# The u product's tiles in another order, with 21 taps of a depthwise convolution run during it

## The chip, the cores and the metric

The kernel runs on one core of a Trainium2 chip. The metric is the device time of one execution in microseconds (us); of several runs the median is taken. The core has five engines with their own instruction queues: PE (TensorE, matrix products into the eight banks of PSUM), DVE (VectorE, elementwise), ACT (ScalarE, activations and copies), POOL (GpSimd) and SP (SyncE, which here issues the loads of weights). Each executes its queue in order; engines wait for each other on semaphores.

## The reference

Two layers of a hybrid backbone over 384 tokens (128 of context, 256 latent) with 1024 features, in fp32. What matters here is the mixer half of a layer:

```python
h = modulate(x, p['norm1'], sh1, sc1)
q, k, v, u, gates = jnp.split(h @ p['w_in'], SPLITS, axis=-1)
q = rms_norm(q.reshape(B, L, N_HEADS, HEAD_DIM), p['q_norm'])
k = rms_norm(k.reshape(B, L, N_KV_HEADS, HEAD_DIM), p['k_norm'])
attn = attend(q, k, v) @ p['w_attn_proj']
a, b = jnp.split(u, 2, axis=-1)
y = a * jax.nn.sigmoid(b)
y = depthwise_conv(y, dw_w, taps=31) + dw_b
conv = jax.nn.silu(layer_norm(y, cln_g, cln_b)) @ p['w_conv_proj']
x = x + g1 * ((g_attn * attn + g_conv * conv) @ p['w_out'])
```

u has 1024 columns: 512 signal columns (a) and 512 gate columns (b). Behind the mixer stands a mixture of 16 experts in each layer.

## The kernel before, in words

Data are held transposed, features on the 128 partitions and the 384 tokens along the free dimension. A "tile" of a product is 128 of its output features for all tokens, in one PSUM bank.

**Around the change, in order, for each layer.** PE computes qkv (nine tiles, banks 4 to 6), then the u product, then the transposes of q and k (L777, L783), then twelve attention units, then the sums for the layer norm over the conv output (L843), and further products.

**The u product** has eight tiles, 0 to 3 signal and 4 to 7 gate; tile 4 + i gates tile i. It is a split product (`wide_split`): h and the weights are each cut into an upper and a lower part, and each of the 8 steps over the inner dimension issues three matmuls of 128x384, at L752 (upper weights, upper h), L753 (upper weights, lower h) and L754 (lower weights, upper h): 24 matmuls a tile. The tiles' banks are written in a table, `("u", [0, 1, 2, 3] * 2)`, by tile number: 0 and 4 share bank 0, 1 and 5 bank 1, 2 and 6 bank 2, 3 and 7 bank 3. `begin(b, n)` makes PE wait until the bank's former tile was taken out. Two tiles share a chunk of weights: tiles 0 and 1 chunk 0, 2 and 3 chunk 1, and so on.

**VectorE** writes the lower parts of h (L1484, tensor `h_lo`, which lies over the memory of `conv` and `csq`) and of the weights (L1488), then does the root-mean-square norms of q and k and their rotary part (L1492 to L1523), then zeroes the margins of `ub` (L1528 to L1530). Only then does it copy the signal tiles 0 to 3 out of PSUM into `ub` (L1534, L1535), each copy freeing the tile's bank, and multiply each by its sigmoid gate (L1539, L1541). ScalarE makes the sigmoids from gate tiles 4 to 7 in turn (L1115), which frees their banks.

**The taps.** The depthwise convolution is 31 taps for each of four channel tiles, 124 DVE instructions a layer (`tap`, L1549 for the first tap of a channel tile, L1552 for the others), each of 414 columns, each adding into `conv`. They run tap by tap over the four channel tiles, so that each waits for the instruction four before it. VectorE does ten or eleven of them in each of the twelve attention units, behind that unit's softmax steps (`soft_b(i)`, `soft_a(i + 1)`: L1568 to L1586).

**Attention.** In unit i PE issues the scores of unit i + 1 (L798), a filler, the transposes of the probabilities of unit i (L808, which waits for VectorE's last softmax step), a second filler, and the product with v (L823). Fillers are tiles of the gate product (L731) and rows of the adaLN product (L682); at unit 7 the latter passes through L693, L1151 and L1457 (`mod_out`).

**Loads.** SP loads weights in chunks of 1 MB, in a fixed order, into six ring slots (L467). Before each load it waits until the last product of the chunk six places before is done; for the u chunks these are tiles 1, 3, 5 and 7.

**Memory.** `conv` and `csq` (the square of conv, written by ScalarE after attention at L1175) lie beside each other; `qT` holds the transposed q, written by ScalarE after the u product.

Of the kernel before, what the change touches and what calls it, by code (L numbers as in the profile page):

```python
# [79 lines left out]
assert len(FILLERS) == 2 * UNITS  # L80

MOD2_AT = FILLERS.index(("ada2", 4)) // 2


def attention_uses():
# [55 lines left out]
def build(nc, A):  # L141
    USES, INIT, MOE_AT, PER = bank_table()
    ctx = ExitStack()
    with ctx:
# [48 lines left out]
        place = over("place", "hT", 0, [P, NT, ROWS])  # L193

        h_hi = over("h_hi", "nat", 0, [P, KD, T])
        h_lo = over("h_lo", "conv", 0, [P, KD, T])
        u_hi = [over(f"u_hi{c}", "mix", c * SLOT, [P, SLOT]) for c in range(3)]
        u_hi.append(over("u_hi3", "probs", 0, [P, SLOT]))
        assert start_of["mix"] >= start_of["conv"] + KD * T * 4 and start_of["mixtmp"] >= start_of["probs"] + SLOT * 4
# [360 lines left out]
        def _(pe):  # L560
# [103 lines left out]
            with pe.Fori(0, DEPTH) as l:  # L664
# [67 lines left out]
                                         start=(k == 0), stop=(k == k_tiles - 1))  # L732
                    last.then_inc(full[b], 1)

                def wide_split(stage, m, k_tiles, per_chunk, hi, lo):

                    c = m // per_chunk
                    if stage == "u":
                        weights_hi, split, n_split = u_hi[c][:], u_split, l * KC + (c + 1)
                    else:  # L740
                        q = SPLIT.index((stage, c))
                        weights_hi, split, n_split = w_hi[:, q % 3, :], w_split, l * len(SPLIT) + (q + 1)
                    if m % per_chunk == 0:
                        pe.wait_ge(split, n_split)
                    b, n = use(stage, m, l)
                    begin(b, n)
                    w = per_chunk * P
                    lower = w_lo[CHUNK_AT[stage, m // per_chunk, 0] % SLOTS]
                    for k in range(k_tiles):
                        o = k * w + (m % per_chunk) * P  # L750
                        upper = weights_hi[:, o:o + P]
                        pe.matmul(ps[:, b, 0:T], upper, hi[:, k, 0:T], start=(k == 0), stop=False)  # L752
                        pe.matmul(ps[:, b, 0:T], upper, lo[:, k, 0:T], start=False, stop=False)  # L753
                        last = pe.matmul(ps[:, b, 0:T], lower[:, o:o + P], hi[:, k, 0:T], start=False, stop=(k == k_tiles - 1))  # L754
                    last.then_inc(full[b], 1)

                pe.wait_ge(h_split, l * KD + KD)
                for m in range(2 * KC):
                    wide_split("u", m, KD, 2, h_hi, h_lo)

                def filler(j):
                    kind, q = FILLERS[j]
# [91 lines left out]
                    wide("aproj", m, KC, 4, lambda k: attnT[:, k, :])  # L854
                pe.wait_ge(conv_split, l * KC + KC)
                for m in range(KD):
                    wide_split("cproj", m, KC, 4, conv_hi, conv_lo)
                pe.wait_ge(merged_split, l * KD + KD)
                for m in range(KD):
                    wide_split("out", m, KD, 2, merged_hi, merged_lo)  # L860

                rms_sum("rms2", l, l * 2 + 1)
                b, n = use("logitsT", 0, l)
# [477 lines left out]
        def _(dve):  # L1341
# [98 lines left out]
            with dve.Fori(0, DEPTH) as l:  # L1440
# [40 lines left out]

                for k in range(KD):
                    dve.wait_ge(h_hi_r, l * KD + (k + 1))
                    dve.tensor_tensor(h_lo[:, k, :], hT[:, k, :], h_hi[:, k, :].bitcast(F32), ALU.subtract).then_inc(h_split, 1)  # L1484
                for c in range(KC):
                    s = CHUNK_AT["u", c, 0] % SLOTS
                    dve.wait_ge(u_hi_r, l * KC + (c + 1))
# [40 lines left out]
                dve.memset(ub[:, :, 0:PAD], 0.0)  # L1528
                dve.memset(ub[:, :, PAD + TC:SEG + PAD], 0.0)
                link(dve.memset(ub[:, :, SEG + PAD + TL:UW], 0.0))  # L1530
                for i in range(KC):
                    b, n = use("u", i, l)
                    dve.wait_ge(full[b], n + 1)
                    dve.tensor_copy(ub[:, i, PAD:PAD + TC], ps[:, b, 0:TC])  # L1534
                    ready(dve.tensor_copy(ub[:, i, SEG + PAD:SEG + PAD + TL], ps[:, b, TC:T]), freed[b], n + 1)  # L1535
                for i in range(KC):
                    b, n = use("u", KC + i, l)
                    dve.wait_ge(freed[b], n + 1)
                    dve.tensor_tensor(ub[:, i, PAD:PAD + TC], ub[:, i, PAD:PAD + TC], sig[:, i % 2, 0:TC], ALU.mult)  # L1539
                    u0 = SEG + PAD  # L1540
                    ready(dve.tensor_tensor(ub[:, i, u0:u0 + TL], ub[:, i, u0:u0 + TL], sig[:, i % 2, TC:T], ALU.mult),  # L1541
                          usig_used, l * KC + (i + 1))

                def tap(n):
                    j, i = n // KC, n % KC
                    src = ub[:, i, j:j + CO]
                    w = dw[:, n:n + 1]
                    if j == 0:
                        dve.tensor_scalar(conv[:, i, :], src, w, par[:, 64 + i:65 + i], ALU.mult, ALU.add).then_inc(tapped, 1)  # L1549
                    else:  # L1550
                        dve.wait_ge(tapped, l * (CK * KC) + (n - KC + 1))
                        dve.scalar_tensor_tensor(conv[:, i, :], src, w, conv[:, i, :], ALU.mult, ALU.add).then_inc(tapped, 1)  # L1552


                def soft_a(i):
                    bk, p = i // 4, i % 4
# [30 lines left out]
                    last.then_inc(p_r, 1)  # L1587

                soft_a(0)
                taps = 0  # L1590
                for i in range(UNITS):
                    soft_b(i)
                    if i + 1 < UNITS:
                        soft_a(i + 1)
                    if i == MOD2_AT:
                        mod_out("mod2", 0, 1)
                    until = CK * KC * (i + 1) // UNITS
                    for n_tap in range(taps, until):
                        tap(n_tap)
                    taps = until  # L1600
# [263 lines left out]
```

## Time and profile before

| What | us |
| --- | --- |
| median of 3 runs | 1336.65 |
| lowest and highest of them | 1334.93 and 1337.78 |
| the profiled execution's own time | 1339.47 |
| its span, from the first instruction to the last | 1337.9 |
| mean granted clock of PE in it | 0.934 |

Times in the profile count from the start of the span. A row of a timeline gives the start, the duration, the engine, the line of the kernel, the operation, what is written and read, how many instructions are merged in it, and in brackets how long the engine had been idle before and what ended that. PEclk is the granted clock of TensorE as a share of 2.4 GHz; it is granted at 1.00 or 0.50 (1.2 GHz), and values between are stretches with both. The first layer takes roughly the first half of the span, the second the rest; the u product runs from 75.5 to 111 us and from 715 to 750 us.

### The profile page before, as it was taken

How to read it: one execution, taken by the hardware profiler on the slowest of the kernel's cores; microseconds unless marked ns; L12 is line 12 of the kernel's file. 1: busy time of each engine (PE TensorE's matmuls, PEld its weight loads, DVE VectorE, ACT ScalarE, POOL GpSimd, SP SyncE). 2: the span in 40 equal slices, each digit the busy share in tenths (PEclk: the TensorE clock that was granted, in tenths of full speed). 3: DMA queues.
4: the chain of work that ended last, by engine and by line, in shares of the span. 5: the costliest groups of instructions: out<-in, count | busy, mean ns of one | idle time of the engine just before them, and what ended most of it. 6: DMA issues, size and time to landing. Idle time of an engine off the chain costs nothing.

```text
span 1337.9 us, 20644 instructions
## 1 busy us (share of the span) xinstructions
PE 1177.0 (88%) x6196; PEld 752.4 (56%) x6197; DVE 699.9 (52%) x1432; ACT 458.8 (34%) x783; POOL 9.2 (1%) x27
## 2 busy tenths in 40 slices
PE   4899999998579799999789999999959968999983
PEld 1796555588354355555359755557826434455543
DVE  2564877764722234444566388776472333334454
ACT  2424545432331133333252354544232222223323
POOL 0000000000000000000000000000000000000000
PEclk7899999999699899999789999999969989999996
DMA  7733645424546789999783264552362888889951
GB/s 295 238 129 99 247 166 185 154 66 141 210 157 249 259 324 394 394 394 394 288 265 117 89 252 166 176 181 66 118 234 96 314 313 321 326 288 396 395 192 48
DMA packets 140908, 305.55 MB, mean 228 GB/s; under 512 B 7136, under 2 KB 47824, under 8 KB 134672
## 3 DMA queue, kind: packets, MB, share of 16 engines
q1 hardware_dynamic: 138160, 301.62, 62.2%
q10 hardware_dynamic: 2528, 2.50, 0.5%
q8 instruction: 51, 0.84, 0.3%
q14 instruction: 41, 0.34, 0.1%
q0 software_dynamic: 128, 0.26, 0.1%
HBM read 302.53 MB, written 1.84 MB: 227 GB/s over the span
## 4 chain that ended last, share of the span: by engine, by line
PE 78%; DVE 10%; issue 6%; ACT 3%; DMA 3%; ACTq 0%; DVEq 0%; SPq 0%
PE ps L595 14%; PE ps L731 14%; PE ps L628 10%; PE ps L598 6%; PE ps L717 5%; PE ps L752 4%; PE ps L754 3%; PE ps L753 3%; PE ps L916 3%; PE ps L653 3%; PE ps L682 2%; PE ps L654 2%; DMA rbias<-in_router_bias 2%; PE ps L823 2%; PE ps L798 1%
## 5 line engine op out<-in xcount | busy, mean ns | idle before, releaser
L1437 DVE SCALAR_TENSOR_TENSOR nat<-ps,weight,nat 128x512 f32<-128x512 f32 x192 | 132.1, 745 | 144.1 <-PE ps L654 144.1
L731 PE MATMUL ps<-hT,ring 128*128 128x384 f32 x512 | 173.8, 493 | 0.0
L1552 DVE SCALAR_TENSOR_TENSOR conv<-ub,dw,conv 128x414 f32<-128x414 f32 x240 | 136.6, 644 | 0.3
L731 PEld LDWEIGHTS ps<-hT,ring 128*128 128x128 f32 x512 | 95.8, 192 | 66.6 <-issue 7.6
L595 PE MATMUL ps<-ring,xgT 128*64 128x256 f32 x896 | 107.0, 391 | 10.5 <-issue 10.3
L1424 DVE TENSOR_TENSOR orow_lo<-ps,orow_hi 64x512 fp32r<-64x512 f32 (+1 forms) x64 | 44.1, 689 | 115.3 <-ACT orow_hi L1073 114.5
L595 PE MATMUL ps<-second,xgT 128*64 128x256 f32 x832 | 98.3, 389 | 6.9 <-issue 5.5
L595 PEld LDWEIGHTS ps<-ring,xgT 128*64 128x64 f32 x896 | 68.7, 140 | 50.6 <-issue 25.8
L1059 ACT ACT_TABLE_LOAD x32 | 41.1, 1283 | 142.4 <-PE ps L595 92.0
L595 PEld LDWEIGHTS ps<-second,xgT 128*64 128x64 f32 x832 | 63.3, 140 | 44.2 <-issue 19.3
L1073 ACT ACTIVATE orow_hi<-ps 64x512 fp32r<-64x512 f32 (+1 forms) x64 | 37.9, 593 | 100.2 <-PE ps L628 99.6
L628 PE MATMUL ps<-second,hidT 128*64 128x512 f32 (+1 forms) x256 | 68.9, 597 | 2.7 <-issue 2.1
L717 PE MATMUL ps<-ring,hT 128*128 128x256 f32 x288 | 67.3, 399 | 4.5 <-DVE hT L1392 2.4
L628 PE MATMUL ps<-ring,hidT 128*64 128x512 f32 (+1 forms) x256 | 65.4, 597 | 4.1 <-ACT hidT L1062 2.3
L1062 ACT ACTIVATE hidT<-ps 128x256 f32<-128x256 f32 (+1 forms) x32 | 13.4, 418 | 155.8 <-PE ps L613 155.8
L717 PEld LDWEIGHTS ps<-ring,hT 128*128 128x128 f32 x288 | 57.8, 202 | 13.3 <-DVE hT L1392 4.6
L653 PE MATMUL ps<-orow_hi,ownT 64*128 64x512 f32 (+1 forms) x192 | 54.5, 474 | 4.4 <-DVE orow_lo L1424 4.4
L682 PE MATMUL ps<-ring,condT 128*32 128x512 f32 x384 | 53.5, 687 | 4.9 <-DVE mod L1457 4.6
L598 PE MATMUL ps<-second,xgT 128*128 128x512 f32 x96 | 47.5, 652 | 10.8 <-issue 10.8
L1417 DVE TENSOR_TENSOR hid<-silu,ps 128x256 f32<-128x256 f32 (+1 forms) x32 | 14.8, 464 | 78.6 <-PE ps L595 46.0
L752 PE MATMUL ps<-merged_hi,w_hi 128*128 128x384 f32 x128 | 44.4, 347 | 5.1 <-DVE merged_lo L1633 5.1
L654 PE MATMUL ps<-orow_lo,ownT 64*128 64x512 f32 (+1 forms) x192 | 47.5, 407 | 0.0
(262 smaller groups left out, 1882.2 us busy)
## 6 DMA issues: line engine op xcount, KB each, us to landing
ring<-in_w_ada SPq DMA_DIRECT2D x48, 1024.0 KB, 7.4
ring<-in_w_e_gate SPq DMA_DIRECT2D x32, 1024.0 KB, 7.9
ring<-in_w_e_up SPq DMA_DIRECT2D x32, 1024.0 KB, 9.0
ring<-in_w_e_down SPq DMA_DIRECT2D x32, 1024.0 KB, 9.0
second<-in_w_e_gate SPq DMA_DIRECT2D x32, 1024.0 KB, 9.6
second<-in_w_e_up SPq DMA_DIRECT2D x32, 1024.0 KB, 11.4
second<-in_w_e_down SPq DMA_DIRECT2D x32, 1024.0 KB, 11.9
ring<-in_w_in SPq DMA_DIRECT2D x30, 1024.0 KB, 5.7
```

Source lines behind the costliest of these rows:

```text
L595: last = pe.matmul(ps[64 * hh:64 * hh + 64, b, 0:256], xgT[:, k, 0:64], slots[at][:, o:o + 256], start=(k == 0), stop=(k == KD - 1))
L598: last = pe.matmul(ps[:, b, :], xgT[:, k, :], slots[at][:, kk * 512:(kk + 1) * 512], start=(k == 0), stop=(k == KD - 1))
L628: last = pe.matmul(out, rows, slots[4 + part][:, o:o + 512], start=(k == 0), stop=(k == KE - 1))
L653: pe.matmul(ps[:, b, :], ownT[a:z, t * P:(t + 1) * P], orow_hi[a:z, o:o + 512], start=True, stop=False)
L654: pe.matmul(ps[:, b, :], ownT[a:z, t * P:(t + 1) * P], orow_lo[a:z, o:o + 512], start=False, stop=True).then_inc(fs[b], 1)
L682: last = pe.matmul(ps[32 * j:32 * j + 32, b, :], condT[:, k, :], ring[c % SLOTS][:, j * 512:(j + 1) * 512], start=(k == 0), stop=(k == KD ...
L717: last = pe.matmul(ps[:, b, 0:256], hT[:, k, t * P:(t + 1) * P], ring[q % SLOTS][:, k * 256:(k + 1) * 256], start=(k == 0), stop=(k == KD ...
L731: last = pe.matmul(ps[:, b, 0:T], ring[c % SLOTS][:, o:o + P], rhs(k), start=(k == 0), stop=(k == k_tiles - 1))
L752: pe.matmul(ps[:, b, 0:T], upper, hi[:, k, 0:T], start=(k == 0), stop=False)
L1424: dve.tensor_tensor(orow_lo[a:z, o:o + 512], ps[a:z, 5 + h, :], orow_hi[a:z, o:o + 512].bitcast(F32), ALU.subtract).then_inc(fr[5 + h], 1)
L1437: dve.scalar_tensor_tensor(sums, ps[:, b, :], weight[:, t, bass.ds(at, 1)], sums, ALU.mult, ALU.add).then_inc(fr[b], 1)
L1552: dve.scalar_tensor_tensor(conv[:, i, :], src, w, conv[:, i, :], ALU.mult, ALU.add).then_inc(tapped, 1)
```

## The change

The u product takes its tiles in the order 0, 1, 4, 5, 2, 3, 6, 7. VectorE still begins with the copies of tiles 0 and 1 where it began before, behind the q and k chain; then it gates both, and does 21 taps of channel tiles 0 and 1 in three lots of seven, with the copy of tile 2 behind the first lot, that of tile 3 behind the second, the gate of tile 2 behind the third, and then the gate of tile 3. The other 103 taps are spread over the twelve attention units. A tap waits for the former tap of its channel tile by a table of places; among the early taps, and for the first twenty in attention, that is the instruction two before it. So that `conv` is free to be written, `h_lo` becomes eight tiles of 384 columns, four over `csq` and four over `qT`. The banks' table, the qkv product, ScalarE's and SP's programs are as they were.

```diff
+U_ORDER = [0, 1, 4, 5, 2, 3, 6, 7]
...
+TAPS = [(j, i) for j in range(CK) for i in range(KC)]
+EARLY = 7
+N_EARLY = 3 * EARLY
+TAP_ORDER = [t for t in TAPS if t[1] < 2][:N_EARLY]
+TAP_ORDER += [t for t in TAPS if t not in TAP_ORDER]
+TAP_AT = {t: n for n, t in enumerate(TAP_ORDER)}
...
-        h_lo = over("h_lo", "conv", 0, [P, KD, T])
+        h_lo = [over(f"h_lo{k}", "csq" if k < 4 else "qT", k % 4 * T, [P, T]) for k in range(KD)]
...
-                        pe.matmul(ps[:, b, 0:T], upper, lo[:, k, 0:T], start=False, stop=False)
+                        pe.matmul(ps[:, b, 0:T], upper, lower_rhs(k), start=False, stop=False)
...
-                for m in range(2 * KC):
-                    wide_split("u", m, KD, 2, h_hi, h_lo)
+                for m in U_ORDER:
+                    wide_split("u", m, KD, 2, h_hi, lambda k: h_lo[k][:])
...
-                    dve.tensor_tensor(h_lo[:, k, :], hT[:, k, :], h_hi[:, k, :].bitcast(F32), ALU.subtract).then_inc(h_split, 1)
+                    dve.tensor_tensor(h_lo[k][:], hT[:, k, :], h_hi[:, k, :].bitcast(F32), ALU.subtract).then_inc(h_split, 1)
...
-                for i in range(KC):
+                def signal_out(i):
                     b, n = use("u", i, l)
                     dve.wait_ge(full[b], n + 1)
                     dve.tensor_copy(ub[:, i, PAD:PAD + TC], ps[:, b, 0:TC])
                     ready(dve.tensor_copy(ub[:, i, SEG + PAD:SEG + PAD + TL], ps[:, b, TC:T]), freed[b], n + 1)
-                for i in range(KC):
+
+                def signal_gated(i):
                     b, n = use("u", KC + i, l)
...
                 def tap(n):
-                    j, i = n // KC, n % KC
+                    j, i = TAP_ORDER[n]
...
-                        dve.wait_ge(tapped, l * (CK * KC) + (n - KC + 1))
+                        dve.wait_ge(tapped, l * (CK * KC) + (TAP_AT[j - 1, i] + 1))
...
+                signal_out(0)
+                signal_out(1)
+                signal_gated(0)
+                signal_gated(1)
+                for q, after in enumerate((lambda: signal_out(2), lambda: signal_out(3), lambda: signal_gated(2))):
+                    for n_tap in range(q * EARLY, (q + 1) * EARLY):
+                        tap(n_tap)
+                    after()
+                signal_gated(3)
...
-                taps = 0
+                taps = N_EARLY
...
-                    until = CK * KC * (i + 1) // UNITS
+                    until = N_EARLY + (CK * KC - N_EARLY) * (i + 1) // UNITS
```

## Rows read from the trace of the kernel before

**Rows 1.** The page: span, and busy time, share and instructions of each engine.

```profile
span 1337.9 us, 20644 instructions
...
PE 1177.0 (88%) x6196; PEld 752.4 (56%) x6197; DVE 699.9 (52%) x1432; ACT 458.8 (34%) x783; POOL 9.2 (1%) x27
```

**Rows 2.** Windows: length, busy us by engine, PEclk, DMA share, GB/s; u product, attention.

```profile
715.00:753.80 38.80, 36.55 (x215) 35.93 (x213) 20.50 (x47) 8.48 (x16) 1.09 (x2) 1.00 0.39 129
114.20:247.00 132.80, 129.95 (x617) 72.16 (x617) 103.15 (x221) 65.30 (x138) 0.00 (x0) 0.97 0.50 178
753.80:884.80 131.00, 128.19 (x617) 71.55 (x618) 103.16 (x221) 65.35 (x138) 0.00 (x0) 0.99 0.51 180
```

**Rows 3.** Timeline of PE in the second layer's u product.

```profile
715.04 0.53 PE L752 MATMUL ps<-h_hi,u_hi 128*128 128x384 f32 x1
...
733.36 0.44 PE L752 MATMUL ps<-h_hi,u_hi 128*128 128x384 f32 x1 [1.12 <-DVE ub L1535]
...
750.30 1.47 PE L777 MATMUL ps<-ident,qkv 128*128 128x128 f32 x12
```

**Rows 4.** Timeline of DVE in the same stretch.

```profile
717.68 2.15 DVE L1492 TENSOR_REDUCE ss<-qtmp 128x30 f32<-128x1920 f32 x1 [1.21 <-ACT qtmp L1104]
...
732.68 0.29 DVE L1534 COPY ub<-ps 128x128 f32<-128x128 f32 x1
732.89 0.42 DVE L1535 COPY ub<-ps 128x256 f32<-128x256 f32 x1
733.44 0.29 DVE L1534 COPY ub<-ps 128x128 f32<-128x128 f32 x1
...
738.60 0.42 DVE L1541 TENSOR_TENSOR ub<-ub,sig 128x256 f32<-128x256 f32 x1
...
754.40 0.42 DVE L1568 TENSOR_SCALAR probs<-ps 128x256 f32<-128x256 f32 x1 [2.67 <-PE ps L798]
```

**Rows 5.** Waits in the second layer's attention: us in total, times, longest.

```profile
DVE probs L1570 <- PE ps L798: 11.9, 5, 3.2
...
PE ps L682 <- DVE mod L1457: 2.3, 1, 2.3
```

**Rows 6.** Timeline of PE at the start of the first layer's out product.

```profile
293.48 0.68 PE L752 MATMUL ps<-merged_hi,w_hi 128*128 128x384 f32 x1 [2.56 <-DVE merged_lo L1633]
293.96 0.52 PE L753 MATMUL ps<-merged_lo,w_hi 128*128 128x384 f32 x1
294.28 0.52 PE L754 MATMUL ps<-merged_hi,w_lo 128*128 128x384 f32 x1
...
296.52 0.45 PE L752 MATMUL ps<-merged_hi,w_hi 128*128 128x384 f32 x1
```

**Rows 7.** Windows right after two longer idle stretches of PE.

```profile
41.50:47.50 6.00, 5.96 (x14) 4.83 (x15) 3.92 (x12) 6.00 (x14) 0.00 (x0) 0.50 1.10 349
448.90:453.60 4.70, 4.61 (x6) 2.03 (x7) 0.00 (x0) 0.00 (x0) 0.00 (x0) 0.50 0.22 87
```

**Rows 8.** Source L753: the matmuls that stream the lower halves.

```profile
L753 PE MATMUL ps<-h_lo,u_hi x128: 331/331/340, 75.9 to 750.0; 128*128 128x384 f32 x128
...
L753 PE MATMUL ps<-conv_lo,w_hi x64: 334/338/340, 274.1 to 928.1; 128*128 128x384 f32 x64
```

**Rows 9.** Timeline of DVE in attention unit 1, second layer: ten taps.

```profile
768.61 5.69 DVE L1552 SCALAR_TENSOR_TENSOR conv<-ub,dw,conv 128x414 f32<-128x414 f32 x10
```

**Rows 10.** Timeline of SP in the second layer.

```profile
732.41 0.38 SPq L467 DMA_DIRECT2D ring<-in_w_in  x1
```

**Rows 11.** Timeline of PE in attention unit 1, second layer.

```profile
769.04 5.33 PE L731 MATMUL ps<-hT,ring 128*128 128x384 f32 x16
```

**Rows 12.** The page's DMA issues: loads from w_in, KB each, us to landing.

```profile
ring<-in_w_in SPq DMA_DIRECT2D x30, 1024.0 KB, 5.7
```

**Rows 13.** The chain in order of time, from 615 to 640 us.

```profile
623.53 14.58 DMA second<-in_w_e_up
```

**Rows 14.** Waits of SP's DMA queue from 270 to 665 us.

```profile
SPq L467 <- PE ps L595: 90.1, 32, 40.3
```

More of the change, by code:

```diff
@@ L733, in wide, with wide_split @@
                     last.then_inc(full[b], 1)
-                def wide_split(stage, m, k_tiles, per_chunk, hi, lo):
+                def wide_split(stage, m, k_tiles, per_chunk, hi, lower_rhs):
                     c = m // per_chunk
@@ L856, in _ @@
                 for m in range(KD):
-                    wide_split("cproj", m, KC, 4, conv_hi, conv_lo)
+                    wide_split("cproj", m, KC, 4, conv_hi, lambda k: conv_lo[:, k, 0:T])
                 pe.wait_ge(merged_split, l * KD + KD)
                 for m in range(KD):
-                    wide_split("out", m, KD, 2, merged_hi, merged_lo)
+                    wide_split("out", m, KD, 2, merged_hi, lambda k: merged_lo[:, k, :])
                 rms_sum("rms2", l, l * 2 + 1)
@@ L1544, in tap @@
                 def tap(n):
-                    j, i = n // KC, n % KC
+                    j, i = TAP_ORDER[n]
                     src = ub[:, i, j:j + CO]
-                    w = dw[:, n:n + 1]
+                    w = dw[:, j * KC + i:j * KC + i + 1]
                     if j == 0:
```

## The prediction

> **What bounds the kernel now.** I read the page first, then the windows of the stretches that the change touches, then the timelines of TensorE and VectorE in the u product, then the waits in attention. The page says that TensorE is busy for 88% of the span and VectorE for 52% [rows 1]: a microsecond counts here only if TensorE gains or loses it. The windows say the same of both stretches in question. In the second layer's u product TensorE works 36.55 of 38.80 us and VectorE 20.50; in attention TensorE works 129.95 of 132.80 us in the first layer and 128.19 of 131.00 in the second, VectorE some 103 in each, taps included [rows 2].
>
> The u product is eight tiles of 24 matmuls. TensorE begins it at 715.04, and tile 4 begins at 733.36, after a wait of 1.12 us that VectorE's copy at line 1535 ends; the transposes behind tile 7 start at 750.30 [rows 3]. Four tiles thus take 16.94 us, 4.235 each. That wait is the one to look at. Tile 4 writes bank 0, which tile 0 filled, and the bank is free once VectorE has copied tile 0 out. VectorE's timeline shows why this is late: from 717.68 on it works through the q and k norms, the rotary part and the zeroing of the margins, and only at 732.68 does it start to copy tile 0; the second half of that copy starts at 732.89 and takes 0.42, so bank 0 is free at 733.31 [rows 4]. Before, four tiles stood in front of this wait and covered all but about a microsecond of it.
>
> In attention it is VectorE that waits for TensorE: 11.9 us in five waits at line 1570 alone. TensorE's largest wait for VectorE is 2.3 us, once, at the mod tile [rows 5], and what it waits for there is queued behind scores that TensorE itself delivers, not behind taps.
>
> **The change part by part.**
>
> *The order of the tiles, 0, 1, 4, 5, 2, 3, 6, 7.* The bank of each tile stays its own: 4 still shares bank 0 with 0, and 5 bank 1 with 1. The copies of tiles 0 and 1 also stay where they were in VectorE's program, behind the whole q and k chain, which hangs on the qkv product and ScalarE and not on the u tiles. So bank 0 is free at 733.31 as before, but TensorE now stands before it after two tiles, at 715.04 + 2 x 4.235 = 723.51. It waits until 733.36, 9.85 us, with nothing else to run: its queue is in order, and behind the wait stand the six other tiles, the transposes and all of attention. From 733.36 there are then six tiles to go where there were four. The end of the product moves by 2 x 4.235 = **8.47 us a layer**. Bank 1 is free 0.75 us after bank 0 (the next copy starts at 733.44 [rows 4]), well before tile 5 wants it.
>
> *The clock after that wait.* An idle TensorE comes back at the lower of its two granted clocks. After only 2.56 us of idle in the first layer's out product, the same kind of split matmul starts 0.32 us apart (293.96 to 294.28), and this lasts from 293.48 to 296.52, 3.04 us [rows 6]; at the full clock it is 4.235 / 24 = 0.176. So 45% of the low time is lost. After longer stretches in which TensorE had idled or worked little, the granted clock was 0.50 (1.2 GHz) for 4.70 us and for 6.00 us [rows 7]. The new wait is longer than all but few of the old, so I exclude a gain and take the middle row: 4.70 x 0.45 = **2.1 us a layer**, with ends 3.04 x 0.45 = 1.4 and 6.00 x 0.45 = 2.7. The Trainium skill (TensorE: Matmul & The Clock Gate, "HAM oscillation — how this bites in real kernels") reckons the extra time as half of the time throttled. By that rule the term would be 4.70 x 0.5 = 2.35, and the whole sum 0.5 us higher.
>
> *Lower halves of h in csq and qT.* The same eight subtractions write them. The matmuls that read them take 331 ns by the median; those that read a lower half which already lies in csq take 338 [rows 8], at the same spacing, since both run at the pace of the loads of weights beside them. Zero, and 128 x 7 ns = 0.9 us for both layers as the upper end, not below zero, as no shorter form is in sight. ScalarE writes qT behind the transposes and csq behind attention, so nobody waits newly.
>
> *The 21 early taps.* Ten taps take 5.69 us in a row, 0.563 each [rows 9]; 21 are 11.8 us a layer. In the u product they lie beside matmuls, in VectorE's idle time. Cover, counted from the end of tile 5: the gate of tile 1 is done after 1.4 (738.60 + 0.42, against tile 4's end at 733.36 + 4.235 = 737.60 [rows 3, 4]), seven taps end at 5.4, the copy of tile 2 takes 0.63 and ends at 6.1, while tile 6 wants bank 2 after two tiles, at 8.47: 2.4 us to spare. Seven more taps and the copy of tile 3 end at 10.7, while tile 7 wants bank 3 at 12.7: 2.0 to spare. The last seven end before tile 7 does, and behind the last gate VectorE waited another 2.67 us for the scores before [rows 4]. So the taps cost nothing where they go. Where they come from they free 11.8 us of VectorE, and that is worth nothing either, because VectorE waits for TensorE there [rows 5]. The end of attention is no different: TensorE passes from the last unit to the sums over conv without a wait for taps.
>
> *SP's queue.* SP waits for the tiles by chunk. The load behind tile 3's release, at 732.41 before [rows 10], now starts when tile 3 ends, at 733.36 + 2.1 + 4 x 4.235 = 752.4, and the load that waits for tile 5 stands behind it. The chunk of the first is used at 769.04 [rows 11], which moves to 779.6; a load from w_in lands in 5.7 us [rows 12], so 27 us are left where 5.7 are needed. Zero. ScalarE's sigmoids keep their order and follow their tiles; POOL's queue does not pass any of this.
>
> **Sum.** 8.47 + 2.1 = 10.6 us a layer, 21.1 for two. The profiled execution took 1339.47 us around its span of 1337.9 [rows 1], 2.8 above the median of the three runs shown, 1336.65; its own successor would take 1360.6. On the median: 1336.65 + 21.1 = **1357.8 us**, slower by 1.6%.
>
> **Rivals.**
>
> *A, the other side: the taps paced attention.* If the softmax steps that TensorE waits for at its probs transposes came late because taps stand in front of them, each layer would get back 11.8 us in its twelve units, more than the 10.6 lost: 1357.8 - 23.6 = 1334.2, no change by what can be told or just faster. It decides from the point where TensorE waits more than 10.6 us a layer for VectorE in attention. All its idle there is 132.80 - 129.95 = 2.85 us and 2.81 [rows 2], which speaks against it. Chance 0.04.
>
> *B, a second wait in the u product.* With two channel tiles instead of four in turn, a tap reads what the tap but one before it wrote. Taps start 0.563 apart though one lasts 0.644, so each runs into the next; a step that waits for its forerunner starts 0.13 after its end (732.89 + 0.42 to 733.44 [rows 4]). At 0.644 + 0.13 = 0.774 a tap, the copy of tile 3 would end 13.5 after tile 5, 0.8 behind what tile 7 wants: 1.6 us over both layers, 1359.4. Against it: the forerunner is two taps back, done before the tap between them is. Chance 0.06. [...]
>
> *C, a later wait swallows part.* At the end of the first layer's experts the chain runs through a weight load for 14.58 us [rows 13]. If that load stood at a fixed time, up to 10.6 us of the first layer would vanish in it: 1347.2. Against it: SP issues those loads when TensorE releases slots (90.1 us of waits for TensorE [rows 14]), so they move with it. Chance 0.05.
>
> **How the numbers follow.** Forecast 0.85, A 0.04, B 0.06, C 0.05. About 0.2% (2.7 us) can be told from no change here. A lies on that edge and is split: faster 0.02, same 0.02, slower 0.96. Range: downwards the low end of the clock (1.4 less in all), the 1.8 us by which the two layers' attention differ by the state of the clock alone [rows 2], once for each layer, and 1.4, half the spread of the runs: 1351.3. Upwards the clock's high end (1.2), B (1.6), the csq reads (0.9), 1.8 once: 1363.3, rounded to 1363.5. C and A are left out.
>
> **What would show it.** In the changed profile a wait of TensorE of some 9 to 10 us before tile 4 in each layer, put down to VectorE's copy of tile 0; a granted clock of 0.50 for 3 to 6 us after it; taps at line 1552's successor between the gates and copies without a further TensorE wait; attention as long as before, with VectorE's busy time there some 12 us smaller; a u product of about 49 us in place of 38.8. I am wrong if TensorE enters tile 4 without that wait, if attention shrinks by more than its 2.85 us of idle, or if the experts give back the delay.

## The result: 1.2 to 1.5% slower, by one wait

The changed kernel took 1354.59 us by the median of four runs (1347.29 to 1361.67), against 1336.51 for the kernel before on the same chip: a ratio of 1.0151 with an interval of 1.0112 to 1.0189. Six more runs, beside seventeen of the kernel before, gave 1350.47 against 1333.26: 1.0122 (1.0094 to 1.0150). The forecast was 1357.8, slower by 1.6%. Both medians lie above the kernel before by more than any doubt, and a little below the forecast (1354.59 inside its range, 1350.47 just under the range's 1351.3, with a kernel before that was then 3 us faster too).

The profiled execution took 1347.29 us, which is the fastest of the first four, while the profiled execution of the kernel before was slower than its median. The spans therefore show less difference than the medians, and the comparisons below go stage by stage.

The page of the changed kernel: span, and busy time, share and instructions of each engine, as in [rows 1].

```profile
span 1345.7 us, 20644 instructions
...
PE 1171.8 (87%) x6196; PEld 751.5 (56%) x6197; DVE 700.4 (52%) x1432; ACT 458.7 (34%) x783; POOL 9.2 (1%) x27
```

The work is the same to the instruction; TensorE is busy for about as long in a longer span. So most of the time was not spent, it was waited. The timeline of TensorE in the second layer's u product shows where, and answers to [rows 3]:

```profile
716.63 0.53 PE L763 MATMUL ps<-h_hi,u_hi 128*128 128x384 f32 x1
...
725.05 0.34 PE L765 MATMUL ps<-h_hi,w_lo 128*128 128x384 f32 x1
734.94 0.69 PE L763 MATMUL ps<-h_hi,u_hi 128*128 128x384 f32 x1 [9.55 <-DVE ub L1546]
735.43 0.52 PE L764 MATMUL ps<-h_lo,u_hi 128*128 128x384 f32 x1
735.75 0.52 PE L765 MATMUL ps<-h_hi,w_lo 128*128 128x384 f32 x1
...
737.99 0.47 PE L763 MATMUL ps<-h_hi,u_hi 128*128 128x384 f32 x1
738.30 0.34 PE L764 MATMUL ps<-h_lo,u_hi 128*128 128x384 f32 x1
...
761.80 1.47 PE L788 MATMUL ps<-ident,qkv 128*128 128x128 f32 x12
```

After two tiles TensorE stands for 9.55 us before tile 4, until VectorE's copy of tile 0 (L1546 is L1535 of before). The next matmuls start 0.32 us apart until 738.30, which is the lower clock; from there they are at their usual pace. The stage from the first matmul to the transposes takes 761.80 - 716.63 = 45.17 us, where it took 750.30 - 715.04 = 35.26 before [rows 3]: 9.91 more. In the first layer it is 10.31 more. The granted clock from the restart until it rose, in the first and in the second layer, columns as in [rows 2]:

```profile
92.38:96.57 4.19, 4.19 (x13) 4.19 (x14) 0.62 (x2) 0.00 (x0) 0.00 (x0) 0.50 0.02 4
734.94:738.28 3.34, 3.34 (x10) 3.34 (x11) 0.62 (x2) 0.00 (x0) 0.00 (x0) 0.50 0.02 5
```

VectorE's timeline of the same stretch, beside [rows 4]:

```profile
719.27 2.15 DVE L1503 TENSOR_REDUCE ss<-qtmp 128x30 f32<-128x1920 f32 x1 [1.20 <-ACT qtmp L1115]
...
734.26 0.29 DVE L1545 COPY ub<-ps 128x128 f32<-128x128 f32 x1
734.47 0.42 DVE L1546 COPY ub<-ps 128x256 f32<-128x256 f32 x1
...
747.16 2.89 DVE L1564 SCALAR_TENSOR_TENSOR conv<-ub,dw,conv 128x414 f32<-128x414 f32 x5
749.96 0.28 DVE L1545 COPY ub<-ps 128x128 f32<-128x128 f32 x1
750.16 0.41 DVE L1546 COPY ub<-ps 128x256 f32<-128x256 f32 x1
750.70 4.02 DVE L1564 SCALAR_TENSOR_TENSOR conv<-ub,dw,conv 128x414 f32<-128x414 f32 x7
754.63 0.28 DVE L1545 COPY ub<-ps 128x128 f32<-128x128 f32 x1
754.84 0.41 DVE L1546 COPY ub<-ps 128x256 f32<-128x256 f32 x1
755.37 4.02 DVE L1564 SCALAR_TENSOR_TENSOR conv<-ub,dw,conv 128x414 f32<-128x414 f32 x7
```

The q and k chain starts 2.64 us after the first u matmul, as before (717.68 - 715.04), and the copy of tile 0 ends at 734.89, 18.26 after that matmul, where it was 18.27 [rows 3, 4]. VectorE's copy of tile 0 comes no later than it did; TensorE comes to the wait two tiles sooner. Seven taps take 4.02 us and the copies of tiles 2 and 3 follow each lot at once.

Windows of the changed kernel: the second layer's u product and both layers' attention, columns as in [rows 2].

```profile
716.60:765.30 48.70, 38.02 (x215) 37.41 (x213) 31.96 (x68) 8.48 (x16) 1.09 (x2) 0.89 0.30 103
123.10:252.00 128.90, 126.42 (x616) 70.66 (x617) 91.79 (x200) 65.27 (x138) 0.00 (x0) 1.00 0.51 183
765.30:895.80 130.50, 128.03 (x616) 71.55 (x617) 91.78 (x200) 65.34 (x138) 0.00 (x0) 0.99 0.51 181
```

VectorE's 21 taps have moved: 31.96 us busy in the first window against 20.50, 91.8 in attention against 103.15 [rows 2]. Attention itself, from its first scores to the sums for the layer norm, is shorter: 128.91 us where it was 132.71 in the first layer (3.80 less) and 130.54 where it was 130.89 in the second (0.35 less). In the first layer its granted clock is higher, 1.00 against 0.97. Whether the taps did this or the clock is what the experiments had to tell. All that TensorE waits for by VectorE and ScalarE from 716 to 892 us (total, times, longest):

```profile
PE ps L763 <- DVE ub L1546: 9.6, 1, 9.6
PE ps L693 <- DVE mod L1468: 1.9, 1, 1.9
PE ps L809 <- ACT kT L1136: 1.1, 1, 1.1
PE ps L809 <- DVE probs L1589: 0.5, 1, 0.5
```

One wait in the u product, not two. And in the chain of the first layer's experts stands, as in [rows 13],

```profile
627.21 14.81 DMA second<-in_w_e_up
```

the same load, as long as before and 3.7 us later: it did not swallow the delay. Yet the first layer's sums come 5.09 us later than before (252.03 against 246.94) and the second layer's u product only 1.59 later (716.63 against 715.04). The stretch between these two events takes 464.6 us here and 464.7 in a second profile of this kernel, against 468.1 and 466.8 in two profiles of the kernel before. The delay is not what shortens it, for in two kernels below with the same wait it takes 468.0 and 467.7; what does was not traced.

### The profile page after: what moved, and what is told of

It reads as the page before. It is cut to its first block, busy times and chain, and to the rows that moved or that the text cites. A ratio compares the mean times of both kernels' runs of the same rounds, so it can differ in the third digit from the quotient of the medians.

```text
span 1345.7 us, 20644 instructions
## 1 busy us (share of the span) xinstructions
PE 1171.8 (87%) x6196; PEld 751.5 (56%) x6197; DVE 700.4 (52%) x1432; ACT 458.7 (34%) x783; POOL 9.2 (1%) x27
## 3 DMA queue, kind: packets, MB, share of 16 engines
HBM read 302.53 MB, written 1.84 MB: 226 GB/s over the span
## 4 chain that ended last, share of the span: by engine, by line
PE 78%; DVE 9%; issue 5%; ACT 3%; DMA 3%; ACTq 0%; DVEq 0%; SPq 0%
PE ps L606 14%; PE ps L742 14%; PE ps L639 10%; PE ps L609 6%; PE ps L728 5%; PE ps L763 4%; PE ps L764 4%; PE ps L765 4%; PE ps L927 3%; PE ps L693 3%; PE ps L664 3%; PE ps L665 2%; DMA rbias<-in_router_bias 1%; PE ps L834 1%; PE ps L809 1%
## 5 line engine op out<-in xcount | busy, mean ns | idle before, releaser
L1448 DVE SCALAR_TENSOR_TENSOR nat<-ps,weight,nat 128x512 f32<-128x512 f32 x192 | 132.2, 745 | 139.8 <-PE ps L665 139.8
L728 PEld LDWEIGHTS ps<-ring,hT 128*128 128x128 f32 x288 | 55.1, 194 | 13.4 <-DVE hT L1403 5.2
L763 PE MATMUL ps<-h_hi,u_hi 128*128 128x384 f32 x128 | 45.2, 353 | 19.1 <-DVE ub L1546 19.1
L1428 DVE TENSOR_TENSOR hid<-silu,ps 128x256 f32<-128x256 f32 (+1 forms) x32 | 14.8, 463 | 78.2 <-PE ps L606 45.6
L693 PE MATMUL ps<-ring,condT 128*32 128x512 f32 x384 | 50.8, 660 | 3.9 <-DVE mod L1468 3.9
## 6 DMA issues: line engine op xcount, KB each, us to landing
second<-in_w_e_up SPq DMA_DIRECT2D x32, 1024.0 KB, 11.4
second<-in_w_e_down SPq DMA_DIRECT2D x32, 1024.0 KB, 12.1
```

The lines of the kernel that those rows point to most:

```text
L693: last = pe.matmul(ps[32 * j:32 * j + 32, b, :], condT[:, k, :], ring[c % SLOTS][:, j * 512:(j + 1) * 512], start=(k == 0), stop=(k == KD ...
L728: last = pe.matmul(ps[:, b, 0:256], hT[:, k, t * P:(t + 1) * P], ring[q % SLOTS][:, k * 256:(k + 1) * 256], start=(k == 0), stop=(k == KD ...
L1448: dve.scalar_tensor_tensor(sums, ps[:, b, :], weight[:, t, bass.ds(at, 1)], sums, ALU.mult, ALU.add).then_inc(fr[b], 1)
```

## The experiments

Ten more runs were made, two of them of the changed kernel and of the kernel before as they are. In each the stages are compared by the same events (the last run has another order there): the u product from its first matmul to the first transposes of q and k, attention from the first scores to the sums for the layer norm.

**The changed kernel once more,** with nothing edited.

> The changed kernel as it is, for its time beside the others on one chip. Theory (bank wait): each layer's u product is 10 to 10.6 us longer, so 1.4 to 1.6% slower, 1355 to 1358 us; the profiled execution of before-and-after, only 7.8 us longer in its span, had luck with the granted clock elsewhere. Rival (given back later): the other stages are really shorter in the changed kernel, by some 12 us, and the median of more runs comes down to about 1345 us.

1350.47 us, ratio 1.0122 (1.0094 to 1.0150). The u product is 10.49 and 9.89 us longer than before, and both attentions are shorter again, by 3.64 and 0.35. So these are no accidents of one execution. The time lies below the 1355 to 1358 expected and above the 1345 of the rival: attention gives a part back.

**Only the wait taken out.** The changed kernel with other banks, so that tiles in the new order fall on banks 0, 1, 2, 3, 0, 1, 2, 3.

```diff
-    ("qkv", [4, 5, 6] * 3), ("u", [0, 1, 2, 3] * 2), ...
+    ("qkv", [4, 5, 6] * 3), ("u", [0, 1, 0, 1, 2, 3, 2, 3]), ...
```

> The changed kernel, but the banks of the u tiles follow the new order (tiles 0, 1, 4, 5 take banks 0 to 3, tiles 2, 3, 6, 7 take them again). Theory (bank wait): TensorE's wait moves back behind four tiles and is about 1.1 us, the u product lasts 38.8 us a layer as before the change, and the time is that of the kernel before, 1334 to 1339 us, although order, early taps and memory are all still there. Rival (taps, order or memory cost by themselves): most of the 1.5% stays, above 1350 us. Second rival (early taps pay once the wait is gone): clearly below 1334 us, down to 1313 us if all 23.6 us of taps were on the path.

1332.65 us in twelve runs, ratio 0.9986 (0.9968 to 1.0005): the whole loss is gone, and nothing more. TensorE's timeline where the fifth tile in turn begins, and the windows of both attentions:

```profile
731.69 0.44 PE L763 MATMUL ps<-h_hi,u_hi 128*128 128x384 f32 x1 [1.13 <-DVE ub L1546]
```

```profile
113.80:246.00 132.20, 129.74 (x616) 72.06 (x616) 91.78 (x200) 65.21 (x138) 0.00 (x0) 0.97 0.49 179
752.10:884.30 132.20, 129.71 (x617) 72.01 (x617) 91.79 (x200) 65.28 (x138) 0.00 (x0) 0.97 0.49 179
```

The wait is the 1.1 us of before again, the u product is within 0.02 us of its former length, and attention takes 132.2 us with 11.4 us fewer of VectorE's work in it. This is the test of rival A: the taps run early, no wait stands against them, and they give back nothing that can be measured (at most 4.3 us by the interval, where A had 23.6). The shorter attention of the changed kernel is thus not owed to the taps.

**Only the order.** The kernel before, with its tiles in the changed order and nothing else: no early taps, h_lo where it was, and VectorE's copies and gates in their old sequence.

```diff
-                for m in range(2 * KC):
+                for m in [0, 1, 4, 5, 2, 3, 6, 7]:
```

> The kernel before with the new order of the u tiles alone: no early taps, lower halves of h where they were. Theory (bank wait): the same wait of 9.6 us before tile 4 and the same lower clock after it, 10 to 10.6 us a layer, 1355 to 1358 us, the same as the changed kernel. Rival (the early taps give something back): this kernel is slower than the changed one by up to 12 us a layer. Rival (early taps cost): it is faster than the changed one.

1352.46 us, ratio 1.0143 (1.0117 to 1.0168).

**Only the wait.** The kernel before in its natural order, with the banks of the second experiment, so that tile 2 waits for the copy of tile 0. Neither order, taps nor memory is changed.

```diff
-    ("qkv", [4, 5, 6] * 3), ("u", [0, 1, 2, 3] * 2), ...
+    ("qkv", [4, 5, 6] * 3), ("u", [0, 1, 0, 1, 2, 3, 2, 3]), ...
```

> The kernel before with its own order of tiles, but banks 0, 1, 0, 1, 2, 3, 2, 3, so that tile 2 has to wait for the copy of tile 0. Nothing else is changed. Theory (bank wait): TensorE waits 9.6 us before tile 2, six tiles follow, and the time is 1355 to 1358 us as with the new order. Rival (the order itself matters, by gate tiles that come before signal tiles, or by the load that waits for tile 3): the time differs from that of the order alone by more than 4 us.

1352.55 us, ratio 1.0144 (1.0112 to 1.0175). TensorE's timeline at the third tile, of the kernel with only the order and of the one with only the wait:

```profile
740.11 0.69 PE L752 MATMUL ps<-h_hi,u_hi 128*128 128x384 f32 x1 [9.54 <-DVE ub L1535]
```

```profile
739.78 0.69 PE L752 MATMUL ps<-h_hi,u_hi 128*128 128x384 f32 x1 [9.54 <-DVE ub L1535]
```

The same wait to 0.01 us, the same loss, and the same banks that made the changed kernel fast make this one slow: what counts is which bank the third tile in turn asks for. The order of the tiles has no price of its own that these runs could tell. Both medians lie 2.5 us below the 1355 to 1358 expected; attention is shorter in these kernels too, as is shown below.

**Half the wait.** The kernel before with the banks 0, 1, 2, 0, 1, 3, 2, 3: the fourth tile waits for the copy of tile 0.

```diff
-    ("qkv", [4, 5, 6] * 3), ("u", [0, 1, 2, 3] * 2), ...
+    ("qkv", [4, 5, 6] * 3), ("u", [0, 1, 2, 0, 1, 3, 2, 3]), ...
```

> The kernel before with banks 0, 1, 2, 0, 1, 3, 2, 3: now tile 3 waits for the copy of tile 0, behind three tiles in place of two. Theory (bank wait: what counts is the number of tiles behind the copy): a wait of 9.55 - 4.24 = 5.3 us, five tiles behind it where there were four, so 4.24 us a layer and 1.3 to 2 us of lower clock; if the drop of the clock at the head of attention is missing as with the longer wait, 1.5 us a layer less: 8 to 12.5 us in all, 1341 to 1346 us beside 1333. Rival (any wait in the u product costs about the same, by the clock): 1350 us or more. On the clock: if the drop at the head of attention comes back in both layers, it is the long wait that removes it; if it stays away, a shorter wait does so too.

1348.49 us, ratio 1.0111 (1.0081 to 1.0142), against 1331.79: 16.7 us by the medians, at least 10.8 by the interval. The median lies 2.5 us above the upper end of what was expected. Yet the u product itself grew by 6.12 and 5.94 us, in each layer one tile (4.235) and 1.7 to 1.9 of lower clock: 12.1 in all, and the profiled execution (1349.81) stands 12.8 above the second one of the kernel before (1337.03, below). So the trace agrees with the expectation, the medians of that comparison only at the end of their interval. TensorE's timeline at the fourth tile:

```profile
738.40 0.69 PE L752 MATMUL ps<-h_hi,u_hi 128*128 128x384 f32 x1 [5.33 <-DVE ub L1535]
```

What the half wait does not do, and the whole one does, lies in attention.

**The kernel before, profiled a second time,** to see how much of a stage's length belongs to the execution and not to the kernel.

> The kernel before once more, for a second profile of it. Theory (the attention that follows the new wait keeps the full clock more often): attention has again 7 to 14 us at the lower granted clock over both layers, where the four kernels with the wait have 3.4. Rival (chance): it lies anywhere from 0 to 14.

1337.03 us. Its attentions take 132.6 and 132.5 us; in the first profile they took 132.8 and 131.0 [rows 2]. The clock was low in them for 13.6 us in all, where 7 to 14 were expected, and for 10.2 in the first profile. TensorE's granted clock falls to 0.50 at most twice in an attention, each time for 3.41 us: at its head, behind the transposes and first scores, and behind the wait for the mod tile at unit 7. Six us at the head of the first layer's attention, by windows (columns as in [rows 2]); first the second profile of the kernel before, then only the order changed, then the half wait:

```profile
114.00:117.00 3.00, 2.48 (x10) 1.67 (x11) 1.22 (x5) 2.12 (x7) 0.00 (x0) 0.70 0.30 123
117.00:120.00 3.00, 3.00 (x8) 1.66 (x7) 2.71 (x11) 1.22 (x1) 0.00 (x0) 0.73 0.00 0
```

```profile
123.00:126.00 3.00, 2.48 (x13) 1.64 (x13) 1.23 (x5) 1.96 (x7) 0.00 (x0) 1.00 0.27 109
126.00:129.00 3.00, 3.00 (x11) 1.80 (x10) 2.71 (x11) 1.21 (x1) 0.00 (x0) 1.00 0.00 0
```

```profile
120.00:123.00 3.00, 2.48 (x8) 1.55 (x8) 1.61 (x7) 2.12 (x7) 0.00 (x0) 0.67 0.13 55
123.00:126.00 3.00, 3.00 (x8) 1.64 (x7) 2.78 (x10) 0.76 (x1) 0.00 (x0) 0.76 0.01 3
```

The head of attention holds the same work in all three; TensorE gets through 24 matmuls in those six us with the long wait before, 18 without it and 16 behind the half wait (the windows begin 0.1, 0.3 and 0.6 us after the first scores). Over the traces the length of an attention, by its events, goes with the number of these drops, not with the taps (the last two kernels below stand apart, since they have no wait of 2 us for the mod tile):

| drops in the attention | kernel and layer | us |
| --- | --- | --- |
| both | before, layer 1; its second profile, both; half wait, both; only memory, layer 1; other banks and early copies (taps early), both | 132.2 to 132.7 |
| mod only | before, layer 2; only memory, layer 2; changed, layer 2, twice; only order, layer 1; only wait, layer 1 | 130.5 to 131.0 |
| none | changed, layer 1, twice; only order, layer 2; only wait, layer 2 | 128.9 to 129.3 |

In the four traces with a 9.55-us wait the drop at the head is missing in all eight layers, and one of the two drops at the mod tile as well. The wait for the mod tile is there in all of them, as here in the first layer of the changed kernel, where no drop follows:

```profile
200.65 1.93 PE L693 MATMUL ps<-ring,condT 128*32 128x512 f32 x16 [1.94 <-DVE mod L1468]
```

After the half wait all four drops are there. So behind the long wait the two attentions together are 3.3 to 4.2 us shorter than in the first profile of the kernel before, and 4.8 to 5.7 shorter than in the second; behind the half wait they are no shorter than in the second. At some 4 us the whole costs 20.2 - 4 = 16 us where the half costs 12.1. In these eight layers the drop at the mod tile goes with the length of the low stretch behind the long wait: it is there in the four layers where that lasted 3.3 to 3.4 us, and missing in the four where it lasted 4.2 to 4.7. So the moment at which the clock rises again may matter, and not only how long TensorE idled; no run separates the two. Within a row of the table the kernels with early taps are the shorter ones by 0.2 to 0.5 us; that is as much as the taps can have given an attention, and the wait for the mod tile is 1.9 us in them in place of 2.3.

**Only the memory.** The kernel before with h_lo over csq and qT.

```diff
-        h_lo = over("h_lo", "conv", 0, [P, KD, T])
+        h_lo = [over(f"h_lo{k}", "csq" if k < 4 else "qT", k % 4 * T, [P, T]) for k in range(KD)]
```

> The kernel before with the lower halves of h in csq and qT and nothing else changed. Theory: no difference that can be measured (0 to 0.9 us), 1332 to 1335 us beside 1333. Rival (where TensorE reads its moving data from matters): L753's matmuls get longer than 331 ns and the u product longer than 35.3 us, several us in all.

1333.40 us in twelve runs, ratio 1.0004 (0.9984 to 1.0024). By source, the matmuls that read h_lo (least, median and longest ns):

```profile
L753 PE MATMUL ps<-h_lo,u_hi x128: 332/338/343, 75.9 to 750.0; 128*128 128x384 f32 x128
```

They take 338 ns as forecast, 7 more than in [rows 8], and the u product is no longer (0.01 us shorter in each layer). That the loads of weights set the pace there, as the prediction has it, fits this, but no run tests it.

**Taking the wait out at VectorE.** The changed kernel with its own banks, the zeroing of the margins first, and the copies of tiles 0 and 1 placed inside the q and k chain.

```diff
+                    if t in (0, 2):
+                        signal_out(t // 2)
...
-                signal_out(0)
-                signal_out(1)
```

> The changed kernel, with the old banks, but VectorE copies tile 0 out after the first norm of q and k and tile 1 after the third, in place of behind the whole chain. Theory (bank wait): TensorE finds bank 0 free when it comes to tile 4, both the new wait of 9.6 us and the old one of 1.1 are gone, the u product lasts 37.5 to 38 us a layer, and the time is 2 to 4 us below the kernel before: 1329 to 1332 us beside 1333. Rival (the order of the tiles or the taps hold TensorE): above 1345 us.

1332.49 us in twelve runs against 1333.18, ratio 0.9986 (0.9969 to 1.0003). The median lies 0.5 us above the 1329 to 1332 expected, and the expected gain is not resolved by the time. In the trace a part of it is there: the u product is 1.37 and 1.36 us shorter than before, since the old 1.1-us wait is gone too. The waits of TensorE for other engines in the second layer's u product and attention:

```profile
PE ps L693 <- DVE mod L1468: 1.9, 1, 1.9
PE ps L809 <- ACT kT L1136: 1.1, 1, 1.1
PE ps L809 <- DVE probs L1589: 0.5, 1, 0.5
```

No row names a copy into ub any more. The largest one left is the mod tile's.

**The mod tile first.** The kernel before with those early copies, and with the mod tile's step on VectorE ahead of the next unit's first softmax step.

```diff
+                    if i == MOD2_AT:
+                        mod_out("mod2", 0, 1)
                     if i + 1 < UNITS:
                         soft_a(i + 1)
-                    if i == MOD2_AT:
-                        mod_out("mod2", 0, 1)
```

> The kernel before with the early copies of tiles 0 and 1, and with the mod tile added up ahead of the softmax step of unit 8 rather than behind it; no early taps, order of tiles as before. Theory (what TensorE waits for in attention is order on VectorE, not taps): the wait of 2.3 us at the mod tile and the lower clock behind it go, 2 to 4 us a layer, with the old wait before tile 4 some 6 to 9 us in all: 1324 to 1328 us beside 1333. Rival (taps hold attention): the wait stays or moves to the probs transposes, and only 2 us are gained.

1324.69 us, ratio 0.9944 (0.9924 to 0.9963). TensorE's timeline there, and the windows of both attentions:

```profile
187.74 1.06 PE L693 MATMUL ps<-sel,nat 128*128 128x8 f32 x8
189.09 1.92 PE L682 MATMUL ps<-ring,condT 128*32 128x512 f32 x16 [0.28 <-DVE mod L1457]
```

```profile
111.50:240.40 128.90, 128.08 (x616) 71.40 (x616) 103.09 (x221) 65.29 (x138) 0.00 (x0) 0.99 0.51 183
744.00:872.80 128.80, 128.00 (x616) 71.49 (x616) 103.07 (x221) 65.25 (x138) 0.00 (x0) 0.99 0.51 183
```

The wait of 2.3 us [rows 5] is down to 0.28, and the drop of the clock behind it is gone in both layers; the one at the head stays. Attention takes 128.9 and 128.8 us, against 132.55 in both layers of the second profile of the kernel before, which has both drops: removing 2 us of waiting was worth 3.6 to 3.7 a layer.

**A version without drops in attention.** On top of that, the transposes of q and k stand before tiles 6 and 7, the first scores before tile 7, a filler before the second scores, VectorE and ScalarE follow this order, and the taps are spread so that fewer stand in front of unit 0's softmax.

```diff
-                for m in range(2 * KC):
+                for m in range(6):
...
+                wide_split("u", 6, KD, 2, h_hi, h_lo)
...
+                wide_split("u", 7, KD, 2, h_hi, h_lo)
...
+                    if i == 0:
+                        filler(0)
...
-                    until = CK * KC * (i + 1) // UNITS
+                    until = 5 + (CK * KC - 5) * i // (UNITS - 1)
```

> As mod_first, and the transposes of q and k stand before tiles 6 and 7 of the u product, the first scores before tile 7, and the first gate filler ahead of the second scores, with five taps in unit 0. Theory: the gap of 5.3 us between the last u tile and the first full gate filler shrinks to nearly nothing and the clock does not fall there, 3 to 5 us a layer more: 1315 to 1321 us beside 1333. Rival (VectorE is then late in unit 0 or 1): a new wait of 1 to 4 us at the probs transposes takes part of it back, 1321 to 1327 us.

1317.76 us (1316.12 to 1319.30), ratio 0.9886 (0.9866 to 0.9907): faster than both kernels, and the least scattered. TensorE's windows from the first scores to the layer norm's sums, tile 7 among them, in each layer, and its only wait for another engine from 700 to 870 us:

```profile
107.10:238.00 130.90, 130.62 (x642) 74.64 (x641) 104.16 (x225) 66.47 (x140) 0.00 (x0) 1.00 0.52 185
735.50:866.30 130.80, 130.52 (x641) 74.58 (x640) 104.17 (x225) 66.47 (x140) 0.00 (x0) 1.00 0.52 185
```

```profile
PE ps L682 <- DVE mod L1466: 0.3, 1, 0.3
```

TensorE works 130.62 of 130.90 us at the full clock, though a whole u tile lies in these windows, and VectorE still has all its taps here. Its edits were not run one by one, so how the 7 us beside the kernel with the mod tile first divide among them stays open.

## Why the prediction was right, and where it was off

*The order and the wait: right.* The forecast was a wait of 9.85 us and 8.47 us of delay a layer; the wait is 9.55 in both (the first two tiles ended 8.76 us after the start, 725.05 + 0.34 - 716.63, and not 8.47, which shortens the wait and not the delay). It is the whole cause, as far as the runs can tell: the order alone and the bare wait cost as much as the change (1.0143 and 1.0144), and other banks take all of it away (0.9986).

*The clock behind the wait: right in kind, a little too large.* The u product grew by 10.31 and 9.91 us; less 8.47 that leaves 1.84 and 1.44, where the sum had 2.1 and its ends 1.4 and 2.7. The low stretch lasted from the restart at 734.94 to 738.28, 3.34 us, and 45% of that is 1.50. In the first layer it was 4.19 us, from 92.38 to 96.57, and 1.89. So the trace bears out the 45% from the spacing of [rows 6], and not the length taken from the middle of [rows 7]. The Trainium skill (TensorE: Matmul & The Clock Gate, "HAM oscillation — how this bites in real kernels") reckons half of the throttled time. An estimate by it is 1.67 and 2.10 us, in both layers more than was measured.

*Attention as long as before: wrong.* This is the step that failed, and its size is the rest of the difference. It was to stay as long as before, or to shrink by its 2.85 us of idle at most, and in the first layer it shrank by 3.8. The idle did not go (126.42 of 128.90 us busy leave 2.48); TensorE's own work became shorter, because drops of the clock are missing. The sum put this at nothing. Only the range allowed for it, with 1.8 us a layer for the state of the clock in [rows 2], taken as chance and not as something that the wait brings. With it the working comes to 10.31 + 9.91 = 20.2, less the 2 or 3 drops of some 1.7 us (3.41 at half the clock) that go: 15 to 17 us, where the two comparisons gave 18.1 and 17.2. The 1 to 3 us between are not traced to a stage. So the first median's place in the range is in part luck: without the 1.8 us a layer the range would begin at 1354.9, above the 1354.59 measured.

*The taps, the memory, SP's queue: right at zero,* by the banks, by the memory alone, and by the single wait of TensorE in the u product. The cover held as worked out: the copy of tile 3 ended at 755.25, and tile 7 asks for its bank at about 761.80 - 4.235 = 757.6, 2.3 us later, where 2.0 were forecast.

*The rivals.* A falls: with the taps early and no wait, nothing is won. B falls: seven taps in a row take 4.02 us, and since the last lasts 0.64 they start (4.02 - 0.64) / 6 = 0.56 apart, not 0.774. The tap that one waits for started 1.12 us earlier and lasts 0.64, so it is done. (The prediction's 0.563 is the same figure: ten taps in 5.69 us start 0.561 apart.) C falls: the load stays 14.8 us long and moves with the work, and the kernels with the order alone and the wait alone take as long between the layers as the kernel before (468.0 and 467.7 us, against 468.1 and 466.8).

## What to carry to other kernels

When tiles of a product are put in another order, list the banks in the new order and ask at each tile who empties that bank and where that step stands in its engine's queue; a bank table by tile number changes its meaning with the order, and here one line of it was worth 1.2 to 1.5%. Work moved off an engine that waits for the bottleneck is worth nothing until the bottleneck waits for it. And cost a stall in three parts: the time itself, the slow stretch behind it, and what it does to the clock in later stages, which can be a gain; the short waits in front of such stretches were the better targets, as the two fastest versions show.

## What the runs showed of the hardware that was not expected

After a stall of 9.55 us later clock drops were missing: eight layers of eight were without the one at the head of attention, some 40 us after the wait began, where the kernels whose u product waits for 5.33 us at most had it in twelve of fourteen layers (the fastest version, with another order at that head, left aside). Why is not settled. The length of the idle stretch is one candidate. The other is when the clock rose: the first scores came 26.3 to 27.0 us after it in the eight layers, and 22.3 and 22.5 us after it behind the half wait. No run varied the distance between the wait and attention.

A wait of 2 us can cost more than its length: behind the mod tile's wait the granted clock was 0.50 for 3.41 us in sixteen of the twenty layers that have this wait. In the four traces where one layer has this drop and the other has none, the one without it is 1.5 to 1.8 us shorter. A single such drop, the one at the head, shows in [rows 2] only as 0.97 against 0.99.

Taps that add into the same accumulator two instructions apart start 0.561 us apart, and so do taps four apart [rows 9], though one lasts 0.644: at these distances the dependence costs nothing that can be told, and the gap of 0.13 that stands between a dependent copy and the next does not appear.
